# Attention stage: a tile's projection products in three blocks of 24 instead of 24, 24, 12 and 12

**Profiler page.** One profiled execution on the slowest core, in us unless ns is written; L12 is line 12 of the kernel. 1 busy time (PEld: TensorE's weight loads), 2 busy tenths in 40 slices (PEclk: granted clock), 3 DMA queues, 4 the chain that ended last, 5 costly groups with the idle time before them and its releaser, 6 DMA issues. The chain is left out here.

```text
span 1640.3 us, 46729 instructions
## 1 busy us (share of the span) xinstructions
PE 1584.5 (97%) x20178; PEld 1294.8 (79%) x20178; DVE 806.2 (49%) x1152; ACT 878.3 (54%) x1833; POOL 502.4 (31%) x355
## 2 busy tenths in 40 slices
PE   6999999999999899999998999999999997999999
PEld 5788888888888788899986777777877776777787
DVE  4445544454445530111226677677677677534432
ACT  6566566656665631222247777777777676224320
POOL 2423221222121012221123456456456456300000
PEclk9999999999999999999999999999999999999999
DMA  6322211122213543433353222222222236186652
GB/s 244 93 77 94 73 48 61 55 73 61 60 43 116 195 134 116 135 108 112 113 173 125 76 90 76 82 90 75 83 90 75 82 99 223 58 310 219 212 172 77
DMA packets 136302, 184.43 MB, mean 112 GB/s; under 512 B 59153, under 2 KB 88337, under 8 KB 135842
## 3 DMA queue, kind: packets, MB, share of 16 engines
q1 hardware_dynamic: 129186, 170.83, 32.1%
q10 hardware_dynamic: 6912, 10.62, 1.8%
HBM read 122.42 MB, written 59.55 MB: 111 GB/s over the span
## 5 line engine op out<-in xcount | busy, mean ns | idle before, releaser
L681 PE MATMUL a_ps_proj<-a_w_hi,a_x_hi 128*128 128x512 f32 x384 | 156.6, 408 | 0.0
L681 PE MATMUL a_ps_proj<-a_w_hi,a_x_lo 128*128 128x512 f32 x384 | 150.7, 392 | 0.0
L681 PE MATMUL a_ps_proj<-a_w_lo,a_x_hi 128*128 128x512 f32 x384 | 150.1, 391 | 0.0
L589 DVE SCALAR_TENSOR_TENSOR a_stage<-a_ps_s,a_new_bias 128x256 f32<-128x256 f32 x64 | 27.1, 424 | 230.8 <-PE a_ps_s L708 230.8
L2525 PE MATMUL r_ps_gate<-gate_w_hi,gate_x_hi 128*128 128x512 f32 x272 | 118.9, 437 | 4.4 <-PEq L66 3.4
L1185 DVE SCALAR_TENSOR_TENSOR j_out<-j_ps,j_rest,j_part 128x512 f32<-128x512 f32 (+2 forms) x45 | 29.0, 644 | 174.4 <-ACT j_last_cols L1129 134.3
L2525 PE MATMUL r_ps_gate<-gate_w_lo,gate_x_hi 128*128 128x512 f32 x272 | 111.4, 409 | 0.0
L362 POOL TENSOR_TENSOR a_xT<-a_xT,a_row 128x1024 f32<-128x1024 f32 x17 | 40.3, 2372 | 229.5 <-DMA a_row<-scratch_rstd 223.7
L473 ACT ACTIVATE a_stage<-a_stage,a_small 128x640 f32<-128x640 f32 (+4 forms) x128 | 95.8, 752 | 0.9 <-DVE a_small L597 0.9
L1059 POOL TENSOR_TENSOR j_v_prev<-j_v_prev,shift_x 128x512 f32<-128x512 f32 x17 | 22.6, 1329 | 228.1 <-DMA j_v_prev<-scratch_v_raw 215.6
L708 PEld LDWEIGHTS a_ps_s<-a_kT,a_qT 64*128 64x128 f32 x592 | 59.8, 186 | 33.1 <-issue 28.0
(11 more groups left out here) (412 smaller groups left out, 4671.3 us busy)
## 6 DMA issues: line engine op xcount, KB each, us to landing
a_xT<-in_x_T SPq DMA_DIRECT2D x17, 512.0 KB, 3.3
scratch_xT<-a_xT SPq DMA_DIRECT2D x17, 512.0 KB, 2.6
raw<-scratch_xT SPq DMA_DIRECT2D x17, 512.0 KB, 4.8
scratch_gates<-r_gate_out SPq DMA_DIRECT2D x34, 256.0 KB, 2.4
z_gate<-scratch_gates SPq DMA_DIRECT2D x17, 512.0 KB, 4.1
a_x<-in_x_prompt SPq DMA_DIRECT2D x16, 512.0 KB, 3.5
o_x<-in_x_prompt SPq DMA_DIRECT2D x14, 512.0 KB, 4.7
out_y_prompt<-o_y SPq DMA_DIRECT2D x14, 512.0 KB, 2.9
```

Of the source, the lines that this page charges most:

```text
L589: nc.vector.scalar_tensor_tensor(out=out[:, :, OLD:WIN], in0=ps_new, scalar=SCALE, in1=new_bias[:, 2 * c:2 * c + 2, :], op0=ALU.mult, op1= ...
L681: mm = nc.tensor.matmul(ps_proj[:], a[n % 2][:, k, :], w[:, k, g * AW:(g + 1) * AW], start=(k == 0 and i == 0), stop=(k == KT - 1 and i == 2))
```

**Old kernel.**

| | before |
|---|---|
| time, median of 3 runs | 1641.29 us (1640.09 to 1645.84) |
| profiled execution | 1642.08 us, span 1640.3 us |
| TensorE (PE) busy | 1584.5 us, 97% |
| weight loads (PEld) busy | 1294.8 us, 79% |
| ScalarE (ACT) busy | 878.3 us, 54% |
| VectorE (DVE) busy | 806.2 us, 49% |
| granted TensorE clock, mean | 0.991 |

**Task.**

```python
proj = rms_norm(h_p, norm_gain[l]) @ w_in[l]
att, rcols, g_r = split_projection(proj)
q, k, v, g = jnp.split(att, 4, axis=-1)
q, k = rms_norm(q, q_gain), rms_norm(k, k_gain)          # per head
# kb, vb: for each chunk of 64 queries its own chunk and the 8 before it
s = jnp.einsum('bnqhd,bnkhd->bnhqk', qc, kb) * (Dh ** -0.5)
s = s + rel_bias(table, q_off, k_off)
p = jax.nn.softmax(jnp.where(valid, s, finfo.min), axis=-1)
o = jnp.einsum('bnhqk,bnkhd->bnqhd', p, vb)
```

**Modification.** For tiles 1 to 15 the block of 12 projection products behind the third stretch is left out, and the block behind the fourth stretch has 24 instead of 12. Tile 0 stays as it was. The products themselves, their order among each other, and the attention work are unchanged.

```diff
@@ -787,13 +787,13 @@
                 weigh_values(t, 0)
                 turn_qk(t + 1, 0)
                 turn_probs(t, 1)
-                fill(12)
+                fill(0 if t > 0 else 12)
 
                 scores(t, 3)
                 weigh_values(t, 1)
                 turn_qk(t + 1, 1)
                 turn_probs(t, 2)
-                fill(12)
+                fill(24 if t > 0 else 12)
             weigh_values(TILES - 1, 2)
             turn_o(TILES - 2)
             turn_probs(TILES - 1, 3)
```

**Effect.** New time over old: 1.0137, so slower.

| | before | after |
|---|---|---|
| time, median of 5 runs | 1640.69 us (1640.05 to 1645.84) | 1664.35 us (1662.07 to 1667.98) |
| profiled execution's span | 1640.3 us | 1663.9 us |
| TensorE busy | 1584.5 us, 97% | 1587.4 us, 95% |
| mean granted TensorE clock | 0.991 | 0.989 |

The ratio is 1.0137, 95% interval 1.0122 to 1.0153: slower by 1.4%; the medians are 23.7 us apart. TensorE does the same 20178 matmuls. In the profiled executions its busy time is 2.9 us longer and its idle time 20.7 us longer (76.5 against 55.8 us), so most of the time went into standing still.

What follows compares the result with a forecast made beforehand. TensorE was taken to bound the attention stage; new waits of 12 x 1.36 + 0.86 + 1.0 + 1.2 = 19.4 us, plus 1 to 2 us for releases, gave 1641.3 + 21 = 1662 us, range 1656 to 1668.

Steps and rivals of the forecast that it cites:

- TensorE bounds the stage: Attention stage, 60 to 660 us: TensorE busy 595.23 of 600 us, so only a newly opened wait counts.
- The moved products are paid in full behind the fourth stretch: Late tile: twelve more products cost 2.72 us there, the fourth stretch's scores start only 1.36 us earlier; 1.36 us lost.
- ScalarE is not late: Third stretch's eviction: ScalarE starts when the transposes end, so nothing brings its end at 430.21 us forward.
- The sum of 19.4 us and 1 to 2 us for releases: Tiles 1 to 15: 12 x 1.36 + 0.86 + 1.0 + 1.2 us, plus an allowance for releases without a row.
- The stages behind it gain nothing: Stages after attention: no gain forecast, and no term for them in the sum.
- The way to no slowdown: Third block: eviction hardly holds TensorE, only 0.24 us block-opening cost goes in 15 tiles; 1638 us; within 0.5% given 0.05.
- The rival reading: Fourth block, posed with the experiments: moved work or the long block costs the time, not the uncovered eviction; no chance given.

**Why the prediction was right.**

TensorE goes through four stretches of attention work in each tile, with a block of independent projection products behind each; the change empties the third block and makes the fourth twice as long. The main cause of the slowdown is a wait that the removed block had covered: in each of 15 tiles TensorE now stands idle, 1.48 us in a full tile and 0.98 us in tile 1, until ScalarE has evicted the transposed probabilities of the third stretch. These 15 waits add up to 21.0 us in the profile of the changed kernel, where the kernel before has none of them, and the attention stage is 21.0 us longer (492.2 against 471.2 us). The whole kernel went from 1640.69 to 1664.35 us; 1662 was forecast, within 1656 to 1668.

- *TensorE bounds the stage, so only a new wait matters: right.* From 60 to 540 us it was busy for 479.66 of 480 us before and for 460.09 after, at a granted clock of 1.00 both times. The row that the prediction read, 60 to 660 us, reaches 113 us beyond the end of the stage at 547 us; the inner row says the same more strongly.
- *The moved products are paid in full behind the fourth stretch, 2.72 us, and the fourth stretch begins only 1.36 us earlier, so a full tile loses 1.36 us: right in mechanism, a little short.* The fourth block is 5.80 - 3.08 = 2.72 us longer in tile 12, as forecast. From the last transposes of the third stretch to the scores of the fourth it was 431.57 - 428.50 = 3.07 us and is 1.86 us, 1.21 us earlier, so the tile is 1.50 us longer. The missing 0.15 us is the release, 0.14 us from the end of ScalarE's instruction to the start of the scores, which the sum had no row for and allowed for with 1 to 2 us. It came to 12 x 0.15 = 1.8 us in the full tiles. Tiles 1, 2 and 3, with fewer slots, became 0.95, 1.07 and 1.30 us longer, where 0.86, 1.0 and 1.2 were forecast. The Trainium skill, "Perfetto Trace Analysis", section "Per-instruction lifecycle: what the profiler-reported window actually captures", says that the time in which a semaphore update reaches the other engines lies outside the reported window of the instruction; by that rule the gap is to be expected, and the trace agrees, with 0.14 us.
- *ScalarE is not late, so nothing brings the eviction forward: right.* It starts 0.42 us after the start of the last transposes both before the change (428.92 - 428.50) and after it (444.06 - 443.64). With the eviction cut to two of five slots, and TensorE's instructions left as they were, the waits fell from 21.0 to 12.7 us and the stage by 7.1 us, so it is the length of the eviction that sets the wait.
- *The sum of 19.4 us and 1 to 2 us for releases: right.* The stage measures 21.0.
- *The stages behind it gain nothing: right, but they were 2.9 us longer in the profiled execution (1096.2 against 1093.3 us), and no run shows why.* That part is the same program, and over the eight kernels profiled here it took 1092.0 to 1097.9 us. The granted clock was 0.76 from 1380 to 1420 us in the changed kernel, against 0.96 in the matching 1360 to 1400 us before, but the clock does not order these lengths: from 260 to 240 us before the end it was 0.83 in the kernel with 1092.0 us and 0.93 in that with 1097.9. The medians of the whole kernel moved further than the stage in six of the seven other kernels, by 2.4 to 3.4 us (2.7 us for the change), also in the one with 8 and 16 products, where no wait was new; with the empty block behind the fourth stretch it was -0.2 us. So this remainder does not follow the wait. In each kernel the stage's own change lies within the interval of the ratio, so whether it is noise or a small cost of any edit stays open. The forecast had no term for it.
- *The way to no slowdown, that the eviction hardly holds TensorE: it does not happen with an empty block, but it does with a small one.* With 8 products left in the third block and 16 in the fourth, the kernel took 1.0008 times the time before (0.9984 to 1.0033) and the wait was gone; with 4 and 20 the waits were 6.9 us, the stage 8.2 us longer and the time 1.0061 times that before. Eight products are 8 x 0.228 = 1.8 us; from the block's first weight load to the end of the eviction it was 430.21 - 428.61 = 1.60 us before, and 1.74 with the release.
- *The rival reading, that the long block in its new place is at fault, falls.* With 24 products in the third block and none behind the fourth stretch the kernel took 1663.55 us and showed the same 1.48 us waits one stretch later.

That scores waits at all, though it writes other bytes than the eviction reads, comes from how the kernel lays out its PSUM banks: only the products with the newest key tile write a bank that the eviction reads, the one that it reads last, and not all of them, as the description of the kernel and the prediction have it. The Trainium skill, "PSUM — Partial Sum Buffer", section "PSUM bank collisions raise a hardware error", asks for semaphores by bank (or by bank and quadrant) and not by address; the kernel keeps to that, and no run here tried it without. The products with the old key tiles write other banks. With only the two newest products held back to the end, the waits fell from 21.0 to 5.0 us, but the stage by only 4.2 us, because that order costs 7.2 us of stage by itself (the kernel before, with no more than that order, took 1.0057 times its time).

**What to carry to other kernels.**

A block of independent products between two dependent stretches is worth having up to the time that the other engine needs for its part, here about 1.8 us or eight products. What lay beyond could be moved without making the stage longer; the empty block cost 1.5 us in each full tile, on an engine that had been busy for 479.66 of 480 us. To price such a move, take the end of the releasing instruction in the timeline of before, add the release (0.14 us from ScalarE to TensorE here), and compare with the start of the waiting one. When a wait is moved to a later place in a stretch, count what the new order costs before counting what it hides.

**What was not expected of the hardware.**

- Two products in different row halves that write one bank, one held until the other has ended, took 0.96 us from the first start to the next work, where the whole of scores with other products between the two took 1.28 us. The Trainium skill, "PSUM — Partial Sum Buffer", section "PSUM bank collisions raise a hardware error", says that different row tiles cannot write one bank at the same time. The kernel's own semaphore between the two fits that, and what the trace adds is its price, 1.83 against 1.28 us for a stretch's scores, when nothing stands between the two.
- The granted clock was 0.76 of 2.4 GHz on average for 40 us in the late part of one execution of the changed kernel, so some of it was at 1.2 GHz; TensorE was busy for 33.4 of these 40 us. In the matching stretch of the kernel before it was 0.96, with 32.65 us busy. A fall in that place is in all eight profiles: from 260 to 240 us before the end the clock was between 0.77 and 0.93. Waits of 1.5 us, one in each 34 us, left it at 1.00.
